# Reordering the z products, the dt decay and the state steps in the hybrid mixer of a 13-stage float32 kernel

## What was changed

All four z products stand together before the loop, on all three engines, and the SiLU of z on ScalarE follows them there, ahead of the copies of the rope keys. normed(1) and the dt decay move on VectorE out of the loop to a place between the wl splits of z 2 and z 3; the transposes of dt and its cumulative sum (key dtk) move from the first step of states() to a place behind the z products, and dt gets a buffer of its own. The steps of states() are cut anew (turned 0 to 5, state 0 to 2 each in other steps, one idle step before the last removed), and the last step is run before the output projection begins instead of behind its first half.

```diff
@@ -900,8 +900,15 @@
                 done.then_inc(formed, (s, "qu", sd, k))
             else:
                 done.then_inc(used, g)
-    for t in range(2):
+    for t in range(4):
         product(s, ("z", t), hh, hl, h)
+    b = banks.take((s, "dtk"))
+    pe.wait_ge(worked, (s, "ad"))
+    for a, src in enumerate((A(13), A(43))):
+        for k in range(4):
+            c = 32 * a + 8 * k
+            done = pe.tr(b[:, c:c + 8], src[32:40, 128 * k:128 * k + 128], ident[32:40, 32:40])
+    done.then_inc(formed, (s, "dtk"))
     b = banks.take((s, "kpe"))
     pe.wait_ge(pooled, (s, "kpe"))
     for k in range(4):
@@ -982,13 +989,6 @@
         PV = [None, sp[:, 10, :], sp[:, 11, :], sp[:, 12, :]]
         X3 = T3[0][:, :]
         E2 = [T3[1][:, :], sp[:, 13, :]]
-        b = banks.take((s, "dtk"))
-        pe.wait_ge(worked, (s, "ad"))
-        for a, src in enumerate((sq[1], ad)):
-            for k in range(4):
-                c = 32 * a + 8 * k
-                done = pe.tr(b[:, c:c + 8], src[32:40, 128 * k:128 * k + 128], ident[32:40, 32:40])
-        done.then_inc(formed, (s, "dtk"))
         b = banks.take((s, "ends"))
         ends = ad.rearrange("p (b n) -> p b n", n=128)[:, :, 127]
         for hd in range(8):
@@ -1042,12 +1042,14 @@
                 done = pe.mm(bs[:, 4 * t + k:4 * t + k + 1], E2[t % 2][:, 128 * k:128 * k + 128], ones[:, 0:1])
             done.then_inc(formed, (s, "ys", t))
 
-        for c in range(3):
-            turned(c)
-        yield 1
-        for c in range(3, 6):
-            turned(c)
-        yield 1
+        turned(0)
+        turned(1)
+        yield 1
+        turned(2)
+        turned(3)
+        turned(4)
+        yield 1
+        turned(5)
         for g in range(2):
             b = banks.take((s, "gm", g))
             for k in range(4):
@@ -1055,9 +1057,11 @@
                 done = pe.mm(b[:, r], A(20 + g)[:, r], A(22 + g)[:, r])
             done.then_inc(formed, (s, "gm", g))
         yield 1
-        for c in range(3):
-            state(c)
-        yield 1
+        state(0)
+        yield 1
+        state(1)
+        yield 1
+        state(2)
         weigh(0)
         yield 1
         weigh(1)
@@ -1096,9 +1099,7 @@
         else:
             next(ssd, 0)
 
-    product(s, ("z", 2), hh, hl, h)
     heads_turned(0)
-    product(s, ("z", 3), hh, hl, h)
     for hd in range(10):
         if hd < 8:
             scores(hd)
@@ -1116,6 +1117,7 @@
         for q in range(4):
             done = pe.tr(b[:, 128 * q:128 * q + 128], A(12 + q)[:, 128 * j:128 * j + 128], ident[:, :])
         done.then_inc(formed, (s, "cat", j))
+    next(ssd, 0)
     rest = begin(s, [("out", 0), ("out", 1)], ch, cl, (s, "c"), (0, 1, 2, 3))
     while next(ssd, 0):
         pass
@@ -1630,7 +1632,10 @@
     gate(0)
     product(s, "z", 1)
     q_root(1)
-    gate(1)
+    for t in range(1, 4):
+        gate(t)
+    act.own()
+    act.f(A(24, 4), A(24, 4), ACT.Silu).then_inc(curved, (s, "z"))
     act.wait_ge(formed, (s, "kpe"))
     act.f(T1[1][64:96, :], ps((s, "kpe"))[64:96, :], ACT.Copy).then_inc(curved, (s, "kpe"))
     act.f(A(11)[64:96, :], ps((s, "kpe"))[64:96, :], ACT.Copy).then_inc(left((s, "kpe")), (s, "kpe"))
@@ -1752,11 +1757,7 @@
             act.wait_ge(worked, (s, "conv", 3))
             act.f(A(16, 4), A(16, 4), ACT.Silu).then_inc(curved, (s, "xb", 0))
 
-    gate(2)
     heads_turned(0)
-    gate(3)
-    act.own()
-    act.f(A(24, 4), A(24, 4), ACT.Silu).then_inc(curved, (s, "z"))
     for hd in range(10):
         if hd < 8:
             scores(hd)
@@ -2383,7 +2385,7 @@
     ss, rs = A(38)[:, 64:160], A(38)[:, 160:256]
     signed = A(3)[:, 0:128]
     kq = t8[3][:, 0:1]
-    dt, ad, w8 = sq[1], A(43), acc
+    dt, ad, w8 = A(13), A(43), acc
     cm = sq[0][:, :]
     TKt = T1[0][:, 0:64].rearrange("p (a b h) -> p a b h", a=2, b=4)
 
@@ -2491,6 +2493,17 @@
     product(s, "z", 1)
     sums(1)
     product(s, "z", 2)
+    normed(1)
+    dve.wait_ge(curved, (s, "dln"))
+    dve.tt(dt[32:40, :], dt[32:40, :], w8[32:40, :], ADD).then_inc(worked, (s, "dt"))
+    dve.own()
+    dve.ts(w8[32:40, :], dt[32:40, :], acol[32:40, l:l + 1], MUL).then_inc(worked, (s, "adt"))
+    dve.own()
+    dve.wait_ge(pooled, (s, "cm"))
+    dve.scan(ad[32:40, :], cm[32:40, :], w8[32:40, :]).then_inc(worked, (s, "ad"))
+    product(s, "z", 3)
+    dve.wait_ge(formed, (s, "dtk"))
+    dve.copy(T1[0][:, 0:64], ps((s, "dtk"))[:, 0:64]).then_inc(left((s, "dtk")), (s, "dtk"))
 
     def PT(hd, k):
         return A((0, 9)[hd % 2] + 1)
@@ -2587,15 +2600,14 @@
 
         dve.wait_ge(pooled, (s, "X3"))
         shares(X3, 64).then_inc(worked, (s, "X3"))
-        dve.wait_ge(formed, (s, "dtk"))
-        dve.copy(T1[0][:, 0:64], ps((s, "dtk"))[:, 0:64]).then_inc(left((s, "dtk")), (s, "dtk"))
         dve.wait_ge(formed, (s, "ends"))
         dve.copy(al, ps((s, "ends"))[:, 0:32].rearrange("p (h b) -> p b h", b=4)).then_inc(left((s, "ends")), (s, "ends"))
         dve.own()
         dve.tt(de, TKt[:, 1], al, SUB).then_inc(worked, (s, "de"))
-        for c in range(3):
-            turned(c)
-        yield 1
+        turned(0)
+        turned(1)
+        yield 1
+        turned(2)
         turned(3)
         yield 1
         for g in range(2):
@@ -2650,19 +2663,8 @@
             next(ssd, 0)
         else:
             convolved(t)
-        if t == 2:
-            normed(1)
-        if t == 3:
-            dve.wait_ge(curved, (s, "dln"))
-            dve.tt(dt[32:40, :], dt[32:40, :], w8[32:40, :], ADD).then_inc(worked, (s, "dt"))
-            dve.own()
-            dve.ts(w8[32:40, :], dt[32:40, :], acol[32:40, l:l + 1], MUL).then_inc(worked, (s, "adt"))
-            dve.own()
-            dve.wait_ge(pooled, (s, "cm"))
-            dve.scan(ad[32:40, :], cm[32:40, :], w8[32:40, :]).then_inc(worked, (s, "ad"))
 
     heads_turned(0)
-    product(s, "z", 3)
     for hd in range(10):
         if hd < 8:
             scores(hd)
```

## The computation

```python
def hybrid_mixer(h, cos, sin, w_in, ...):
    proj = h @ w_in
    q_a, kv_a, k_pe, z, xbc, dt_raw = jnp.split(proj, ...)
    ...                                     # norms, rope: q_full, k_full, v
    attn_out = causal_attention(q_full, k_full, v)          # 8 heads
    xbc = jax.nn.silu(conv(xbc, conv_w) + conv_b)
    xs, bm, cm = jnp.split(xbc, ...)
    dt = jax.nn.softplus(dt_raw + dt_bias)
    a = -jnp.exp(a_log)
    y = ssd_chunked(xs, dt, a, bm, cm) + d_skip[:, None] * xs   # cumsum of dt*a, 4 chunks of 128
    yg = (y * jax.nn.silu(z)).reshape(b, s, SSD_GROUPS, ...)
    yg = rmsnorm_2(yg, ones) * ssd_norm_w
    return jnp.concatenate([attn_out, yg], axis=-1) @ w_out
```

## Where the time went without the edit

| | |
|---|---|
| median of 3 runs | 3400.05 us (3399.22 to 3401.71) |
| profiled execution | 3401.71 us, span 3400.0 us, mean granted TensorE clock 0.981 |
| TensorE matmul / weight load busy | 98% / 81% of the span |
| VectorE / ScalarE / GpSimd busy | 52% / 34% / 2% |
| chain that ended last | PE 89%, DVE 6%, ACT 3%, issue 1%, DMA 1% |

### One profiled run, no edit

The page is one execution under the profiler, slowest core; times in us unless marked ns, Lnnn a source line. Parts: engine busy times, 40 slices in busy tenths (PEclk is TensorE's granted clock), DMA queues, the critical chain, the costliest instruction groups (busy, mean ns, idle before and its releaser), DMA issues.

```text
span 3400.0 us, 37008 instructions
## 1 busy us (share of the span) xinstructions
PE 3320.0 (98%) x15359; PEld 2743.0 (81%) x15359; DVE 1781.8 (52%) x2517; ACT 1157.1 (34%) x1598; POOL 68.3 (2%) x96
## 2 busy tenths in 40 slices
PE   7999999999999999999999999999999999999999
PEld 6888876888888888887788887877788888878887
DVE  5664365666446664364666545775433347553332
ACT  4322253322233222362322223553322235432221
POOL 1000000000000000000000001100000010000000
PEclk9999999999999999999999999999999999999999
DMA  5443321444333443321244432211222322023322
GB/s 150 139 148 115 106 75 62 129 144 142 110 115 112 137 137 126 96 80 57 75 149 137 132 115 83 84 38 38 81 93 96 103 73 79 9 75 99 97 95 68
DMA packets 334141, 339.85 MB, mean 100 GB/s; under 512 B 12182, under 2 KB 329048, under 8 KB 333976
## 3 DMA queue, kind: packets, MB, share of 16 engines
q1 hardware_dynamic: 332696, 333.98, 30.8%
q0 software_dynamic: 1280, 3.50, 0.4%
HBM read 335.36 MB, written 2.10 MB: 99 GB/s over the span
## 4 chain that ended last, share of the span: by engine, by line
PE 89%; DVE 6%; ACT 3%; issue 1%; DMA 1%; POOL 0%; SPq 0%; DVEq 0%; POOLq 0%; ACTq 0%
PE ps L135 88%; DVE ar L100 1%; ACT ar L95 1%; PE ps L138 1%; DVE ar L108 1%; DVE wl L100 1%; ACT L95 1%; ACT wh L95 1%; ACT ch L95 0%; DVE ar L117 0%; DMA raw<-in_ffn_w 0%; DMA ar<-in_ple_proj 0%; DVE ar L104 0%; DVE x L100 0%; DVE hl L108 0%
## 5 line engine op out<-in xcount | busy, mean ns | idle before, releaser
L135 PE MATMUL ps<-hh,wl 128*128 128x512 f32 x2760 | 1091.9, 396 | 21.7 <-DVE hl L108 14.8
L100 DVE TENSOR_TENSOR wl<-raw,wh 128x1024 fp32r<-128x1024 f32 (+2 forms) x547 | 655.2, 1200 | 825.0 <-ACT wh L95 824.6
L135 PE MATMUL ps<-hl,wh 128*128 128x512 f32 x2760 | 1080.8, 392 | 0.0
L135 PE MATMUL ps<-hh,wh 128*128 128x512 f32 x2760 | 1080.3, 391 | 0.0
L95 ACT ACTIVATE wh<-raw 128x1024 fp32r<-128x1024 f32 (+2 forms) x547 | 560.2, 1027 | 495.4 <-PE ps L135 480.8
L135 PEld LDWEIGHTS ps<-hh,wl 128*128 128x128 f32 x2760 | 522.5, 189 | 138.3 <-issue 30.2
L135 PEld LDWEIGHTS ps<-hh,wh 128*128 128x128 f32 x2760 | 522.2, 189 | 110.2
L135 PEld LDWEIGHTS ps<-hl,wh 128*128 128x128 f32 x2760 | 523.0, 189 | 105.7 <-issue 0.2
L135 PE MATMUL ps<-uh,wl 128*128 128x512 f32 x1056 | 411.8, 390 | 0.0
L135 PE MATMUL ps<-uh,wh 128*128 128x512 f32 x1056 | 410.9, 389 | 0.0
L135 PE MATMUL ps<-ul,wh 128*128 128x512 f32 x1056 | 410.8, 389 | 0.0
(11 more groups left out here) (213 smaller groups left out, 2710.0 us busy)
## 6 DMA issues: line engine op xcount, KB each, us to landing
raw<-in_ffn_w SPq DMA_DIRECT2D x120, 1024.0 KB, 5.3
raw<-in_w_ada SPq DMA_DIRECT2D x48, 1024.0 KB, 5.2
raw<-in_w_gate_up SPq DMA_DIRECT2D x44, 1024.0 KB, 5.0
raw<-in_m_w_in SPq DMA_DIRECT2D x26, 1024.0 KB, 5.6
raw<-in_w_down SPq DMA_DIRECT2D x16, 1024.0 KB, 5.2
raw<-in_ffn_w SPq DMA_DIRECT2D x16, 768.0 KB, 4.4
raw<-in_w_in SPq DMA_DIRECT2D x12, 1024.0 KB, 5.3
raw<-in_m_w_out SPq DMA_DIRECT2D x8, 1024.0 KB, 5.4
```

What stands on the lines that cost most here:

```text
L100: return self.issue(lambda e: e.tensor_tensor(out, a, b, op))
L135: return self.issue(lambda e: e.matmul(out, l, r, start=start, stop=stop, skip_group_check=True))
```

## Timing with the edit

Slower: a run takes 0.6% more time than it did.

The change made the kernel slower: 3420.6 us (3419.0 to 3422.1) against 3399.8 us, medians of four runs each: a ratio of 1.006 with a 95% interval of 1.0043 to 1.0078, or 20.8 us more. The profiled execution has a span of 3419.9 us against 3400.0 us.

The account below looks back on a forecast made before the run. TensorE was taken to bound the kernel, so only its stalls could change: minus 5.2, minus 3, plus 6.5 us a mixer, minus 3.4 us for two, and a little for smaller waits, gave 3395.5 us, range 3385 to 3407.

Parts of the forecast that it names:

- The stall inside the loop: Head loop, TensorE idle from 2228.9 to 2232.4 us: should go, 3.5 us, plus 1.7 us for slower matmuls behind it.
- The loss before the loop: Before the head loop, TensorE waits for VectorE's scan and SiLU delays key copies: about 6.5 us lost, slower matmuls included.
- The end: Output projection: normalisation overlaps its first half, less a longer wait for the frame means; 3 us gained per mixer.
- The longer wait for the frame means: End of the mixer: a cost already taken off the 3 us gain there; no size of its own given.
- the overlap: End of the mixer: normalisation runs during the projection's first half; 3 us counted after a longer frame wait.
- The sum: One mixer: minus 5.2, minus 3, plus 6.5, so minus 1.7 us; minus 3.4 us for two.
- The strongest way to the other side: Decay and SiLU hold TensorE longer before the loop, the end gains nothing: 3408 us; chance of slower 0.18.

## Review

### Why the prediction was wrong

**The main cause.** The change put VectorE's dt decay and ScalarE's SiLU of z in front of the first attention scores. TensorE, which had been busy there without a gap, then stood idle for 4.25 us in each mixer until VectorE's scan ended, and ran at a granted clock of 0.50 for the next 11.3 us. With only the decay and its transposes put back in their old places, 13.4 of the 20.8 us were left: TensorE then stood idle for 4.45 us in each mixer for the key copies of ScalarE, which stood behind the SiLU. With the SiLU put back as well, 17 of the 20.8 us were gone (3404.0 us, 3.6 us over the kernel before on the same chip). With all of the change kept and the idle time filled with 18 useless matmuls, 12 us were gone. The second cause lies at the end of the mixer: two small instructions of VectorE in a late place, worth 9 us (below). No run mended both.

**The stall inside the loop: right.** The prediction said that taking normed(1) and the decay out of the loop would end a stall of 3.5 us (3.0 us of it idle, around two transposes), with 1.7 us more for the matmuls that run slow behind it. The trace has no such stall any more, and between heads 1 and 2 TensorE gained 5.2 us in the first mixer. In the second it gained 3.5 us, since there the matmuls behind the stall had run at full clock before (5.6 us for 24 at a granted clock of 1.00, in the first mixer 7.2 us at 0.76). Moving normed(1) was enough for this: with the decay put back into the loop and the z products and the new steps kept, the gain between heads 1 and 2 stayed at 5.2 and 3.5 us. So for this stall the decay need not have moved.

**The loss before the loop: right in kind, too small.** The scan was forecast to end near 2207.5 and the first scores to start near 2210.8; they came at 2206.8 and 2211.5. But the whole loss was put at 6.5 us, and the first scores alone came 7.4 us late (7.8 in the second mixer), counted from the start of the mixer; up to the scores of head 1 the loss grew to 10.9 and 12.1 us. The mis-sized term is the slow clock. From 2204.6, where the first scores started in the kernel before, to 2210.8 is 6.2 us, so 6.5 us left 0.3 us for matmuls that run slow from there on; up to the scores of head 1 it was 3.5 and 4.3 us. The kernel with the filled wait shows the whole price: its delay at head 1 was 6.3 and 6.5 us, so waiting and the work ahead of the scores cost about what the prediction had for everything, and the slow clock came to 4.6 and 5.6 us on top. The small transposes and scores behind the idle wait, with a pause of 0.82 us in between, ran at 0.50 for all of their 11.3 us.

The Trainium skill, page "TensorE: Matmul & The Clock Gate", section "What's actually happening", has it that the throttled state is the default, and activity releases it, with 1.2 and 2.4 GHz as the two levels. The trace agrees: 0.50 behind the idle wait, 1.00 in the same instructions when the wait was filled.

**The end: wrong.** The prediction counted 3 us of gain per mixer, as the normalisation of the state-space output now overlaps the first half of the output projection. The projection does run without a pause, but it starts later. The step that failed is the place of two small instructions of VectorE (v8): the change had moved them into the last step, so they stand behind the copies of the attention output and ran ten microseconds after their input was ready. GpSimd waited for them and TensorE for GpSimd, 3.55 us, and the transposes behind that wait ran at half clock. The longer wait for the frame means (the sums over each token that the normalisation needs) was named in the prediction; it is 1.85 us, where the kernel before had none. From the transposes of the attention output to the end of the projection the full change lost 0.7 us in the first mixer and 2.0 in the second, and gained nothing. Putting v8 one step earlier took 9 us off the kernel (3411.4 us), and the same stretch then gained 4.3 and 3.5 us on the kernel before; from head 2 on, with the wait for the frame means in it, 2.0 and 1.9 us. So the overlap was worth about 2 of the 3 us that were counted, with v8 in time. The new steps by themselves, without anything moved before the loop, cost 9.8 us (3408.9 us), 2.7 of them, by the profile, at the stall in the loop of the second mixer, where the clock behind the stall was lower than before.

**The two losses don't add.** The work before the loop alone cost 23.2 us and the new steps alone 9.8 us, together 33.0, but the full change cost 20.8 us. One piece of the difference shows in the traces: with the moved work and the old steps, TensorE waits 1.90 us in the first state steps of each mixer, and 0.16 us with the new ones. That is 3.5 of 12.2 us; the rest stays open. Why each part of the loss between head 2 and the output transposes has just its size (2.6 and 1.3 us in the full change) was not isolated either.

**The sum.** Forecast was a gain of 1.7 us for a mixer; measured was a loss of 9.1 us in the first and 11.8 us in the second. Of the difference, 4.4 and 5.6 us are the loss before the loop (forecast 6.5, measured 10.9 and 12.1); 0 and 1.7 us the gain inside the loop (forecast 5.2, measured 5.2 and 3.5); and 6.4 and 6.3 us the way from head 2 to the end of the projection (forecast a gain of 3, measured a loss of 3.4 and 3.3). The strongest way to the other side was named, decay and SiLU holding TensorE before the loop with nothing gained at the end, but its time of 3408 us was too near: it had no room for the slow clock, nor for a loss at the end.

### What to carry to other kernels

Before moving work of a second engine ahead of a point where the bottleneck engine arrives, compare when that engine arrives with when the moved work ends: here 2202.7 against 2206.8, and work that had cost 5.2 and 3.5 us inside a busy loop cost, with the SiLU moved along, 10.9 and 12.1 us in front of it. Move only what the stall needs: here normed(1) ended it, and the decay did not have to go. An idle gap of TensorE can cost more than its own length: this one of 4.25 us brought 4.6 and 5.6 us of slow clock. Filling the gap with useless matmuls shows how much of the loss is clock. When steps of a shared schedule are cut anew, follow every producer, the smallest too, on its own engine: two instructions of 0.17 us, moved behind four copies, undid the whole gain at the end (a loss of 0.7 and 2.0 us, where 4.3 and 3.5 us are gained with the two in time).

### What the runs showed of the hardware that was not expected

More work made the kernel faster: 18 extra matmuls of 128x512 in a wait of 4.25 us, in each of two mixers, took about 12 us off the time, and the transposes and scores behind them took 6.6 us at clock 1.00 instead of 11.3 us at 0.50.

The slow clock after a gap is not the same each time: after the stall of about 3 us inside the loop of the kernel before, the next 24 matmuls took 7.4 us in the first mixer and 5.7 us in the second. With decay, transposes and SiLU put back, the same 21 scores and transposes behind waits of 2.08 and 2.12 us took 3.46 us at a granted clock of 1.00 in the first mixer and 6.34 us at 0.54 in the second. So in these runs neither the length of the gap nor the matmuls behind it settle the price, and what does was not isolated.

With the decay and its transposes put back, the copy ahead of the SiLU's table load ended at 2202.77 us, the load took from 2202.79 to 2204.07, and the SiLU began at 2204.08. The Trainium skill, page "ScalarE: Activation LUTs", section "What ACT_TABLE_LOAD costs", has the same 1.28 us for the load, and adds a drain of about 1.38 us to each switch; the trace shows none of that size on either side of the load, and the measurement decides.
